# A decoder layer on eight cores: first projections by token tile, small tile last, squares accumulated by ScalarE

**Profiler page.** How to read it: one execution, slowest core, us unless ns; L and a number is a source line. 1 busy time by engine, 2 the same in 40 slices (tenths; PEclk the granted TensorE clock), 3 DMA queues, 4 the chain that set the end, 5 groups by cost and what they waited for, 6 DMA issues and landing times.

```text
span 829.1 us, 13127 instructions; the slowest of 8 cores (817.6 to 829.1 us)
## 1 busy us (share of the span) xinstructions
PE 753.2 (91%) x4404; PEld 394.7 (48%) x4404; DVE 504.3 (61%) x814; ACT 319.7 (39%) x563; POOL 196.5 (24%) x266
## 2 busy tenths in 40 slices
PE   2577598968899989999999999999999999999996
PEld 1333344534354444444455445756666644444442
DVE  8587979899965658952475575222222235667665
ACT  3558585767638338634633623211111100000000
POOL 5523522353133224220323211211100001011100
PEclk9999799899999999999999999999999999999998
DMA  6899660647388665454446842999954063233211
GB/s 174 186 168 169 181 179 6 179 96 160 98 191 192 116 149 122 127 131 83 103 99 125 176 138 75 216 182 189 193 93 75 3 228 106 102 103 131 76 61 67
DMA packets 49874, 108.81 MB, mean 131 GB/s; under 512 B 7432, under 2 KB 25608, under 8 KB 49296
## 3 DMA queue, kind: packets, MB, share of 16 engines
q0 software_dynamic: 11456, 39.59, 29.8%
q1 hardware_dynamic: 33024, 63.53, 24.7%
q10 hardware_dynamic: 5328, 4.85, 1.8%
HBM read 114.99 MB, written 32.61 MB: 178 GB/s over the span
## 4 chain that ended last, share of the span: by engine, by line
PE 72%; DMA 9%; DVE 8%; ACT 5%; issue 4%; POOL 1%; SPq 0%; DVEq 0%; ACTq 0%; POOLq 0%
PE ps L941 36%; PE ps L1128 18%; PE ps L766 5%; PE ps L813 4%; PE ps L779 3%; DMA h_d<-s_X 3%; DMA s_win<-w_in 3%; DMA s_wgu<-wgu 2%; PE ps L789 1%; DVE s_bst L1569 1%; PE ps L925 1%; DVE s_X L1617 1%; DVE s_X L1613 1%; DVE s_U L1660 1%; DMA s_hTf<-sg 1%
## 5 line engine op out<-in xcount | busy, mean ns | idle before, releaser
L941 PE MATMUL ps<-s_hT,s_wgu 128*128 128x512 bf16 (+3 forms) x1760 | 320.1, 342 | 7.1 <-DMA s_wgu<-wgu 5.9
L941 PEld LDWEIGHTS ps<-s_hT,s_wgu 128*128 128x128 bf16 x1760 | 172.8, 99 | 145.0 <-issue 17.3
L1128 PE MATMUL ps<-s_wd,s_gT 128*128 128x512 bf16 x704 | 152.3, 379 | 1.0 <-DVE s_gT L1814 1.0
L1387 ACT ACTIVATE s_stmp<-ps 128x512 f32<-128x512 f32 (+3 forms) x110 | 56.6, 514 | 156.3 <-PE ps L941 146.6
L1814 DVE TENSOR_TENSOR s_gT<-s_stmp,ps 128x346 bf16<-128x346 f32 (+3 forms) x73 | 38.8, 532 | 126.0 <-PE ps L941 124.7
L1128 PEld LDWEIGHTS ps<-s_wd,s_gT 128*128 128x128 bf16 x704 | 68.7, 98 | 84.2 <-issue 1.6
L766 PE MATMUL ps<-s_hT,s_win 128*128 128x512 bf16 (+1 forms) x448 | 95.1, 368 | 3.9 <-DMA s_win<-w_in 3.9
L630 POOL DMA_DIRECT2D s_wgu<-wgu x50 | 28.3, 565 | 197.0 <-PE ps L941 140.7
L1814 DVE TENSOR_TENSOR s_gst<-s_stmp,ps 128x512 bf16<-128x512 f32 x37 | 25.3, 685 | 80.4 <-ACT s_stmp L1387 38.6
L766 PEld LDWEIGHTS ps<-s_hT,s_win 128*128 128x128 bf16 x448 | 40.5, 102 | 53.0 <-issue 15.3
L779 PE MATMUL ps<-s_win,s_hT 128*128 128x512 bf16 x256 | 62.1, 393 | 1.5 <-ACT s_gt L1283 1.3
(11 more groups left out here) (184 smaller groups left out, 914.3 us busy)
## 6 DMA issues: line engine op xcount, KB each, us to landing
s_wgu<-wgu POOLq DMA_DIRECT2D x50, 512.0 KB, 7.9
s_dres<-h_d SPq DMA_DIRECT2D x16, 512.0 KB, 3.8
y_p<-s_dres SPq DMA_DIRECT2D x32, 256.0 KB, 2.2
s_X<-xp SPq DMA_DIRECT2D x14, 512.0 KB, 4.7
h_d<-s_X SPq DMA_DIRECT2D x14, 512.0 KB, 5.0
h_d<-s_Rr SPq DMA_DIRECT2D x14, 512.0 KB, 5.7
s_Rr<-h_d SPq DMA_DIRECT2D x12, 512.0 KB, 4.4
s_wd<-wd POOLq DMA_DIRECT2D x11, 512.0 KB, 15.2
```

Source lines behind the costliest of these rows:

```text
L941: m = e.matmul(ps[:, b, 0:N], lhsT=wgu[:, x, g, k, :], rhs=hT[:, k, c0:c0 + N], start=(k == 0), stop=(k == 7))
L1128: t = e.matmul(ps[0:P, b, :], lhsT=gT[:, f, c0:c0 + P], rhs=wd[:, f, 512 * half:512 * half + 512], start=(f == 0), stop=(f == NF - 1))
L1387: e.activation(out=stmp[:, 0:N], in_=ps[:, M.bank("gu", f, t, 0), 0:N], func=AF.Silu).then_inc(*up("act_done", "ev", "gu", f, t, 0))
```

**Timings so far.**

| | before |
|---|---|
| median of 3 runs | 829.2 us |
| the profiled execution: time, and span of its slowest core | 830.64 us, 829.1 us |
| spans of the 8 cores | 817.6 to 829.1 us |
| TensorE matmuls busy | 753.2 us (91%) |
| VectorE busy | 504.3 us (61%) |
| ScalarE busy | 319.7 us (39%) |
| GpSimd busy | 196.5 us (24%) |
| moved by DMA | 108.81 MB |

**Computes.**

```python
h = LayerNorm(x)                                   # tokens, samples and meta tokens
p = h @ w_in                                       # x-branch, gate, q, k, v, output gate, low-rank forget gate
u = conv_b + sum(full[:, j:j + T] * conv_w[j] for j in range(4))   # full = 3 old rows (samples: their state) + x-branch
y_lru = RG_LRU_scan(u) * gelu(gate)
o = gated_linear_attention(q, k, v, log_sigmoid(a_low_rank @ al_w + al_b) / 16)
o = o * rsqrt(mean(o * o, -1) + 1e-6)              # for each of 4 heads of 128 values
y_gla = o * gn_g * silu(output_gate)
h = LayerNorm(alpha * h + concat(y_lru, y_gla) @ w_out)
h = LayerNorm(alpha * h + (silu(h @ wg) * (h @ wu)) @ wd)
```

**Change tried.**

- Start: the tile order becomes 1, 2, 3, 4, 0. As soon as a token tile has been transposed, its 128 columns of the low-rank projection and of the first x-projections are computed, and the 32-row tile's projections come after them and share one bank. All of the copies `evT` are done by ScalarE (before, VectorE did those of tiles 1 and 3).
- `w_in`: the eight parts are issued two behind each tile's scale factor, beginning with the second factor computed.
- Residuals: tiles 1 to 3 stay in their buffers and are neither spilled nor reloaded.
- Samples' convolution: GpSimd multiplies and sums the three old rows ahead; VectorE adds the sum once per block.
- Squares: four activations per group with an accumulated sum replace one activation and a VectorE reduce.

```diff
-        for t in range(5):
-            rstd(0, t)
-            if t >= 2:
-                load_win(t - 2)
-        load_win(3)
+        rstd(0, 0)
+        for i in range(4):
+            rstd(0, XO[i])
+            load_win(2 * i)
+            load_win(2 * i + 1)
...
+        w.wait_ge(*at("sw", 1))
+        e.tensor_tensor(out=sct[:, :, 0, :], in0=sct[:, :, 0, :], in1=sct[:, :, 1, :], op=ALU.add).then_inc(
+            *up("pool_done", "sw01"))
...
-        for t in range(5):
-            T(0, t)
+        def a_part(b, j):
+
+            cols = slice(512 + 128 * j, 640 + 128 * j)
+            for s in range(2):
+                for i in range(4):
+                    t = e.matmul(ps[32 * i:32 * i + 32, b, 128 * j:128 * j + 128], lhsT=wa[:, 2 * i + s, :],
+                                 rhs=hT[:, 2 * i + s, cols], start=(s == 0), stop=(s == 1))
...
+        def xl_part(c, b, j):
+
+            cols = slice(512 + 128 * j, 640 + 128 * j)
+            for k in range(8):
+                t = e.matmul(ps[:, b, 128 * j:128 * j + 128], lhsT=wx[c][:, k, :], rhs=hT[:, k, cols], start=(k == 0),
+                             stop=(k == 7))
...
+        T(0, 1, bT[0])
+        w.wait_ge(*at("ev", "T", 0, 1))
+        w.wait_ge(*at("win", 0))
+        a_part(ba, 0)
+        xl_part(0, bx[0], 0)
+        T(0, 2, bT[1])
+        w.wait_ge(*at("ev", "T", 0, 2))
+        a_part(ba, 1)
+        xl_part(0, bx[0], 1)
+        w.wait_ge(*at("win", 1))
+        xl_part(1, bx[1], 0)
+        xl_part(1, bx[1], 1)
...
+        T(0, 4, bT[3])
+        w.wait_ge(*at("win", 2))
+        for j in range(3):
+            xl_part(2, bx[2], j)
+        w.wait_ge(*at("ev", "T", 0, 4))
+        a_part(ba, 3)
+        for c in range(3):
+            xl_part(c, bx[c], 3)
+        b3 = room("xl", 0, 3)
+        T(0, 0)
+        proj(wx[3], 0, 128, slot(1), ps[:, b3, :], "xl", 0, 3)
...
-            e.activation(out=osh[:, :, 0:128], in_=ps[:, M.bank("o", g), :].rearrange("p (h v) -> p h v", v=128), func=AF.Square,
-                         scale=128.0 ** -0.5).then_inc(*up("act_done", "osq", g))
+            if g >= 2:
+                w.wait_ge(*at("ms", g - 2))
+            for h in range(4):
+                t = e.activation(out=osh[:, h, 0:128], in_=ps[:, M.bank("o", g), 128 * h:128 * h + 128], func=AF.Square,
+                                 scale=128.0 ** -0.5, accum_out=ssq[:, g % 2, h:h + 1])
+            t.then_inc(*up("act_done", "osq", g))
...
+            if u < 3:
+                w.wait_ge(*at("h", 0, u + 1))
+                w.wait_ge(*at("cast", 0, u + 1))
+            else:
+                w.wait_ge(*at("res", u))
...
-        for t in range(6):
-            if t < 5:
-                stats(0, t)
-            if t >= 1:
-                fin(0, t - 1)
-            if t >= 3 and not on_act(0, t - 2):
-                evT(0, t - 2)
+        stats(0, 0)
+        stats(0, 1)
+        fin(0, 1)
+        stats(0, 2)
+        stats(0, 3)
+        fin(0, 2)
+        stats(0, 4)
+        fin(0, 3)
+        fin(0, 4)
+        fin(0, 0)
...
-                if n == 0:
-                    w.wait_ge(*at("sct"))
-                    if j >= 1:
-                        w.wait_ge(*at("us0", c, j - 1))
-                    e.scalar_tensor_tensor(out=us, in0=sct[:, c, j, :], scalar=CW(c, j), in1=us, op0=ALU.mult,
-                                           op1=ALU.add).then_inc(*up("dve_done", "us0", c, j))
+                if n == 0 and j == 0:
+                    w.wait_ge(*at("sw012"))
+                    e.tensor_tensor(out=us, in0=sct[:, c, 0, :], in1=us, op=ALU.add).then_inc(*up("dve_done", "us0", c))
...
-            e.tensor_reduce(out=ssq[:, g % 2, :], in_=osh[:, :, 0:129], axis=mybir.AxisListType.X, op=ALU.add).then_inc(*up("dve_done", "ssq", g))
+            e.tensor_scalar(out=rms[:, g % 2, :], in0=ssq[:, g % 2, :], scalar1=RMS_EPS, scalar2=None, op0=ALU.add).then_inc(
+                *up("dve_done", "ssq", g))
```

More of the change, by code:

```diff
@@ L161, in build_once @@
     pvec = tile("pvec", [128, NPV], F32)
-    dvec = tile("dvec", [128, 17], F32)
+    dvec = tile("dvec", [128, 18], F32)
     nhalf = tile("nhalf", [128, 1], F32)
@@ L253, in seq @@
         return 16 if n == 0 else 32
+    XO = [1, 2, 3, 4, 0] + list(range(5, 17))
+    XIX = {t: i for i, t in enumerate(XO)}
     def xslot(t):
-        return (0, 1, 2, 3, 4)[t] if t < 5 else (0, 1, 4)[(t - 5) % 3] if t < 11 else (t - 11) % 2
+        return (0, 2, 3, 5, 1)[t] if t < 5 else (4, 1, 0)[(t - 5) % 3] if t < 13 else (t - 13) % 2
     def xtile(t):
         q = xslot(t)
-        s = (X[:, 0, :], X[:, 1, :], Rr[:, 0, :], Rr[:, 1, :], X4[:, 0, :])[q]
+        s = (X[:, 0, :], X[:, 1, :], Rr[:, 0, :], Rr[:, 1, :], X4[:, 0, :], R2[:, :])[q]
         P = 32 if t == 0 else 128
@@ L289, in lnix @@
     def lnix(L, t):
-        return t % 2 if L == 0 else 2 + UIX[t] % 2
+        return (2 if t == 0 else XIX[t] % 2) if L == 0 else 2 + UIX[t] % 2
     def lnprev(L, t, k):
         if L == 0:
-            return t - k if t >= k else None
+            return XO[XIX[t] - k] if t and XIX[t] >= k else None
         i = UIX[t]
@@ L299, in hbuf @@
     def hbuf(L, t):
-        return hb[:, t % 2, :] if L == 0 and t < 5 else hb[:, L, :]
+        return hb[:, XIX[t] % 2, :] if L == 0 and t < 5 else hb[:, L, :]
     def hbprev(L, t):
         if L == 0:
[L305 to L309, removed]
+            i = XIX[t]
+            return None if i < 2 else (0, XO[i - 2]) if i < 5 else (0, XO[i - 1])
+        return (0, 4) if UIX[t] == 0 else (1, UO[UIX[t] - 1])
     def xrows(t):
@@ L445, in store_S @@
                             in_=Sx(half)[64 * hl_:64 * hl_ + 64]).then_inc(*land("st_gs", "gs", hp, hl_, half))
-        for t in range(5):
[L447 to L450, removed]
+        spill_h(4)
+        load_x(5)
+        spill_h(0)
+        load_x(6)
+        load_x(7)
         spill_h(5)
@@ L601, in pool_prog @@
         w.wait_ge(*at("gw0"))
-        for t in range(5):
-            rstd(0, t)
-            if t >= 2:
-                load_win(t - 2)
-        load_win(3)
+        rstd(0, 0)
[3 more added lines that the diff above has]
+            load_win(2 * i + 1)
+            if i == 1:
+                for g, src in enumerate((gaw, gxw)):
+                    for blk in range(2):
+                        e.dma_start(out=gw[64 * blk:64 * blk + 64, g::2, 64 * blk:64 * blk + 64],
+                                    in_=src.rearrange("(c b) k m -> b k c m", b=2)[blk]).then_inc(*land("ld_gw", "gw", g, blk))
         e.dma_start(out=tri[:], in_=tri_in).then_inc(*land("ld_tri", "tri"))
[L608 to L611, removed]
         e.memset(XL[:, :, 0:3], 0.0).then_inc(*up("pool_done", "xl0"))
+        w.wait_ge(*at("sct"))
+        w.wait_ge(*at("pvec"))
+        for j in range(3):
+            e.tensor_tensor(out=sct[:, :, j, :], in0=sct[:, :, j, :],
+                            in1=pvec[:, j:32:8].unsqueeze(2).to_broadcast([128, 4, NS]), op=ALU.mult).then_inc(
+                                *up("pool_done", "sw", j))
+        w.wait_ge(*at("sw", 1))
+        e.tensor_tensor(out=sct[:, :, 0, :], in0=sct[:, :, 0, :], in1=sct[:, :, 1, :], op=ALU.add).then_inc(
+            *up("pool_done", "sw01"))
+        w.wait_ge(*at("sw", 2))
+        w.wait_ge(*at("sw01"))
+        e.tensor_tensor(out=sct[:, :, 0, :], in0=sct[:, :, 0, :], in1=sct[:, :, 2, :], op=ALU.add).then_inc(
+            *up("pool_done", "sw012"))
         e.memset(qbd[:], 0.0).then_inc(*up("pool_done", "qbd0"))
-        for k in range(4, 8):
-            load_win(k)
         e.dma_start(out=wo[:], in_=w_out).then_inc(*land("ld_wo", "wo"))
@@ L834, in zproj @@
                 *up("mm_done", "mm", "z", n, hp))
-            if n == 0:
+            if (n, hp) == (0, 0):
                 w.wait_ge(*at("ev", "as"))
-                b = room("zs", hp)
-                e.matmul(ps[:, b, 0:32], lhsT=alw[:, 128 * hp:128 * hp + 128], rhs=aT[:, 0:32], start=True,
-                         stop=True).then_inc(*up("mm_done", "mm", "zs", hp))
+                b = room("zs")
+                for i in range(2):
+                    t = e.matmul(ps[:, b, 32 * i:32 * i + 32], lhsT=alw[:, 128 * i:128 * i + 128], rhs=aT[:, 0:32], start=True,
+                                 stop=True)
+                t.then_inc(*up("mm_done", "mm", "zs"))
         def kt(n):
@@ L954, in pe_prog @@
         w.wait_ge(*at("gbev", 7))
-        for t in range(5):
-            T(0, t)
+        def a_part(b, j):
[4 more added lines that the diff above has]
+                                 rhs=hT[:, 2 * i + s, cols], start=(s == 0), stop=(s == 1))
+            if j == 3:
+                t.then_inc(*up("mm_done", "mm", "a", 0))
+        def xl_part(c, b, j):
[3 more added lines that the diff above has]
+                             stop=(k == 7))
+            if j == 3:
+                t.then_inc(*up("mm_done", "mm", "xl", 0, c))
+        bT = [room("T", 0, t) for t in XO[:4]]
+        ba = room("a", 0)
```

(82 more changed lines are left out.)

93 lines of the change are left out of this document (37 added, 56 removed).

**Predicted.** VectorE and its hand-overs to ScalarE and GpSimd were taken to set the pace in the first 60 us and chunk stages up to about 340 us. Sum: 829.2 - 6 - 4 - 1 + 1 = about 819 us, range 811 to 828.

**Effect.** Run time went down by 1.1%.

The kernel after took 819.87 us (median of 4 runs, 819.18 to 820.82) against 828.68 us for the kernel before on the same chip: ratio 0.9892, 95% interval 0.987 to 0.9914, a gain of 8.8 us.

What follows compares the result with a forecast made beforehand.

Steps and rivals of the forecast that it cites:

- The squares: Chunk stages: reduce becomes small add, 0.5 us each, 4 us counted; ScalarE's four accumulating squares cost 1 us.
- The start: First 60 us: 3 us of start, about 3 us idle time, 1.5 us work, less about 1.5 us new waits: 6 us.
- the transfers left out: Chunk stages: the three reloads that fall away, counted as 1 us.
- a wait for w_in: Start: TensorE's 3.94 us wait at 52.62 us should go, w_in being issued earlier without three spills sharing the queues.
- eight small operations of VectorE: Samples' convolution: eight operations of about 0.2 us leave VectorE, counted as 1.5 us of work.
- new waits: Start: about 1.5 us subtracted from the gains there.
- A slower kernel: Squares on the path to the scale factors, early start lost in sample-state waits: about 834 us; slower had chance 0.07.
- What is won early stays won: After the chunk stages up to about 340 us: TensorE is dense to the end, so early gains should last.

**Why the prediction was right.**

The kernel took 819.87 us where 819 was forecast, with a range of 811 to 828; the gain was 8.8 us, forecast 10. The main cause is that TensorE now computes the first projections tile by tile, in the time in which it used to wait for the next tile: with these projections put back behind all four transposes the kernel took 826.5 us, ratio 0.996, and 5.6 of the 8.8 us were gone, all that the new start gains. The second cause is the squares summed by ScalarE: put alone into the kernel before they gave 826.27 us, ratio 0.9955 (0.9939 to 0.9971), 3.7 us. With all of the change but the squares the kernel took 823.96 us, ratio 0.9936 (0.9919 to 0.9954), 5.3 us under the kernel before. By the span of the median core in place of the slowest (means over the executions that the ratios use, one chip) the squares alone gave 2.4 us and all but the squares 3.2 us, so either size is known to some 2 us only.

The direction of every term came as forecast where it could be measured, and the sum came close. Two terms of the start were too large and the squares' a little too small, so a part of the closeness is luck.

**The squares (forecast 3 us net: 4 of relief for VectorE less 1 of ScalarE's cost; measured 3.7 us).** The step holds. VectorE's reduce of 0.678 us became an add of 0.158 us, 16 times. ScalarE's four activations with their accumulator reads take 1.13 us per group in place of 0.593; 1.2 was forecast. With the squares alone, VectorE's busy time fell from 504.3 to 496.1 us and ScalarE's rose from 319.7 to 328.1 us. The kernel is faster all the same, and the forecast's reason fits: VectorE was the fuller of the two where it counts, 52.65 against 39.82 us of the 55 us from 160 to 215 us. One thing beside it stays open. Between 110 and 320 us TensorE ran at the lower of its two clock levels, 1.2 GHz, for 23.9 us in the kernel before and 18.8 us with the squares alone (medians of the cores), and for 17.1 us in the kernel after against 20.5 us with the reduce put back. Whether that is a result of the shorter VectorE work or helps it along is not shown.

On the length of one activation the Trainium skill, page "ScalarE: Activation LUTs", section "What ACT_TABLE_LOAD costs", has a formula for immediate scale and bias: 186 ns and 0.833 ns per element. By that formula a square of 512 columns would take an estimated 613 ns and one of 128 columns 293 ns; the traces agree within 5%, with 593 and 280 ns.

**The start (forecast 6 us, and 1 us for the transfers left out; measured 5.3 us together).** The direction holds, but two of its terms were too large.

The first convolution was forecast 3 us earlier; in the median of the cores it came 1.5 us earlier (39.0 to 37.5 us). VectorE has 3.2 us less to do ahead of the last token tile: one eviction of 0.68 us (the other stood behind that tile) and the two scaling steps of the 32-row tile, 1.27 us each. But the small tile's work had been covering waits that now lie open, 1.57 us for a tile to land and 1.27 us for its scale factor, and the last token tile was normalised only 1.5 us earlier in the median (28.9 to 27.4 us). TensorE then transposed it no earlier than before (30.1 against 30.2 us), because projections stand ahead of it in TensorE's queue and the first of them waits for its weights, 1.44 to 5.09 us on seven of the eight cores. On the core with 5.09 us the first convolution came at 40.8 us. What is won comes behind that transpose, where most of the projections are already done: from there to the first convolution it took 8.8 us before and 7.5 us after. The 32-row tile decides that stretch now: on the slowest core it was transposed at 32.72 us and its small projections began at 35.00 us, and the first convolution at 36.61 us waited for their copy.

The time from the first convolution to the first gate matmul was forecast to shrink by 3 us, 3 for a wait for w_in (the weights of these projections) and 1.5 for eight small operations of VectorE, less 1.5 for new waits. The marks give 1.5 us (15.6 to 14.1). The wait of 3.94 us was that of the slowest core: in the kernel before, four cores had one, of 1.42 to 3.94 us, and took 15.7 to 19.4 us for this stretch; the four without it took 13.7 to 14.6 us, and the eight cores of the kernel after took 13.8 to 14.9 us. So this gain is the wait's; that the eight small operations shortened anything can't be seen. These are comparisons of cores within single executions; the samples' convolution was not undone alone. The forecast gave the loss of the wait to both the earlier issue of w_in and the spills left out. With either of them put back alone, the slowest core had no wait before q and k, so either seems to be enough.

**What the start's gain hangs on.** The prediction gave the early projections and the early w_in no prices of their own. The runs did (ratios to the kernel before, all with the squares):

| first projections | w_in issued late | w_in issued early |
|---|---|---|
| in bulk behind the transposes | 0.9971 | 0.996 |
| by token tile | 0.9945 | 0.9892 |

With the projections back in bulk the first convolution came at 42.4 us, later than in the kernel before (39.0), and the kernel was no better than with the squares alone (0.9955). Early issue of w_in is worth 4.4 us with the projections by token tile and nothing measurable without them. Projections by token tile are worth 5.6 us with early weights and some 2 us without (0.9945 against 0.9971, intervals that overlap; the first convolution at 39.4 against 42.3 us). With late weights the first projection waits 4.60 us and everything queued behind it is late. The new order of the tiles was not undone alone; together with the rest of the start, but without the early projections, it gave nothing.

The early issue also fills the DMA engines sooner (share 1.01 from 10 to 20 us, 0.66 before), and the transfers of other queues pay: the small tile's spill of 64 KB, issued on SyncE's queue, landed after 24.3 us in place of 2.8, and 9.6 us with w_in issued late. The Trainium skill, page "DMA: Bandwidth & Descriptors", section "Issuing engines are not separate DMA queues", says that transfers started by different engines run interleaved on the same 16 DMA engines; the traces agree, with w_in issued by GpSimd and the spill by SyncE. The spill also comes later there, in a busier stretch, than in the kernel before. In the start TensorE waited for no delayed transfer but those of w_in.

The fuller start has a price in clock that the forecast did not have. Until 40 us the granted clock was 1.00 on all cores of both kernels. From 40 to 50 us it stayed there on all eight cores of the kernel before, and was 0.66 to 0.83 on six of the eight in the kernel after, a mean of stretches at 2.4 and at 1.2 GHz; TensorE had been busy for 8.8 of the 20 us from 10 to 30 us, where it had been for 3.4 before (medians). The two cores with 0.66 took 14.9 us from the first convolution to the first gate matmul, the other six 13.8 us.

Not told apart by any run: the kernel after also has ScalarE load its function table at 1.43 us, in idle time, where the kernel before loads it at 6.14 us just ahead of the copies of the normalisation's scale and shift. These copies start at 6.28 us in place of 7.44 us (slowest cores). VectorE's first scaling step waits for its scale factor from GpSimd instead, so the rows show no gain from it.

**The transfers left out (forecast 1 us).** With three spills and three reloads put back the ratio was 0.9913 (0.9885 to 0.9942) against 0.9892 (0.987 to 0.9914). This does not separate; the forecast of 1 us is neither confirmed nor refuted. In the one profiled execution the time was lost in stages 1 and 2 (2 us), not at the start (0 us at the first convolution).

**A slower kernel**, thought possible if all 16 groups of squares stood on the path and the early start was lost in waits for the sample states, did not come: the squares gained, and 4.1 us were still won at the first matmul of stage 1.

**What is won early stays won** was the forecast's premise, and it holds: from the first matmul of stage 3 to the end all the kernels took 502.7 to 503.1 us, and TensorE's clock was 1.00 there.

**What to carry to other kernels.**

When an engine idles between short steps of a prologue, cut the first large job into the same pieces as the prologue and check that its operands arrive as early: here late weights cost 4.4 us of the 8.8, and early weights without the pieces gained nothing measurable. Before moving a small job off the front of a queue, look for the waits it covers. Before counting a wait as a gain, look whether all cores have it: the slowest core waited 3.94 us for weights where four of the eight did not wait at all. Moving work between two engines that costs as much on one as it saves on the other still pays if the receiver has slack in that stage; read the busy shares of the stage, not of the whole span.

**What the runs showed of the hardware.**

- An activation with an accumulated sum was followed by an instruction of its own that reads the accumulator, 0.212 us long and overlapped with its neighbours: pairs of 128 columns started 0.25 us apart, and four of them took 1.13 us.
- VectorE took as long for 32 rows as for 128: 1.31 us for 32 x 1024 and 1.28 us for 128 x 1024. ScalarE's cast too: 1.04 us for 32 x 1024, 1.05 us for 128 x 1024.
- With TensorE fuller at the start, the first drop of its granted clock came earlier: the first stretch at 1.2 GHz began at 40.2 to 53.4 us on the eight cores of the kernel after, and at 53.4 to 81.8 us on those of the kernel before. A clock of 0.66 from 40 to 50 us cost about 1.1 us of a stretch of 13.8 us.
- A 64 KB store landed 2.8 us after its issue with the DMA engines at a share of 0.66, and 24.3 us after it with GpSimd's 1 MB loads issued before it and the share at 1.01.
